# Small operations of the first and last rounds in another order, and the light experts' folds taken from TensorE to ScalarE and VectorE

## Chip, core and metric

One core of one Trainium2 chip runs the whole program. The time is device time of one execution in microseconds (us); lower is better. Before the change: 1422.54 us, the median of three runs (1422.36 to 1423.28).

## What is computed

Two layers of an encoder on 256 tokens of width 1024, in float32. The first layer (dilated attention, memory attention, dense SwiGLU) and the second layer's mixer are not touched by the change. The change is in the last part, a mixture of eight SwiGLU experts of which each token takes two:

```python
for e in range(N_EXPERTS):
    y = y + combine[:, e:e + 1] * _swiglu(t, w_gate[e], w_up[e], w_down[e])
# _swiglu(h, wg, wu, wd) = (silu(h @ wg) * (h @ wu)) @ wd ;  1024 -> 3584 -> 1024
```

## The kernel before

**Precision.** Each float32 weight is used as a rounded part (`hi`, written by ScalarE, ACT, into `HI`) plus a rest (`lo`, the weight less `hi`, written by VectorE, DVE, into `LOD` or `LOE`). Activations are split in the same way. TensorE (PE) multiplies hi by hi, hi by lo and lo by hi.

**Units.** The expert weights come in 336 units of 1 MiB (128 partitions x 2048 floats). Unit k goes through four stations: SyncE (SP) issues its DMA into one of eight raw buffers (six of `RAW`, two `EXTRA`; `load`, line 472), ACT rounds it (`hi_expert`, L820), DVE takes the rest (`lo_expert`, L1405), PE multiplies it. A raw buffer comes free when DVE has done its unit, so SP issues unit k when DVE has finished unit k - 8 (`wait_ge(lo_done, ...)`). A buffer of `HI` comes free when PE has used the unit six before (`used`).

**Heavy and light experts.** The experts are ordered by their number of tokens. Four are heavy: up to 128 tokens fill the columns of the stationary operand, and a unit takes 12 matmuls of 128x512 (three per block). Four are light: up to 64 tokens (`HC`), whose hi part stands in columns 0 to 63 and whose lo part in 64 to 127 of one stationary tile (`XES`, `EHTS`), so that a unit takes 8 matmuls. The product then lies in two halves of the partitions of PSUM, rows 0 to 63 from the hi part and 64 to 127 from the lo part, and the two must be added. This is the fold: ACT copies the bank to SBUF (`light_gate`, L919, into `GS`; `light_up`, L925, into `US`), and PE multiplies the copy by a 0/1 matrix `FOLD` in full float32 and writes the sum back to the bank (`fold_gate`, L2031; `fold_up`, L2035). ACT's silu (`light_silu`, L930) and DVE's product (`light_mult`, L1490) read the folded bank. `fold_y` (L2026) is the like for an expert's result, once per light expert.

**Rounds.** Each expert has seven steps of 512 hidden columns. The main loop has 26 rounds, `for r in range(LAG, HEAVY_STEPS)`, written out by hand once for each engine. A round takes 12 units: heavy gate (0, 1), heavy up (2, 3), light down of the step before (4, 5), light gate (6, 7), light up (8, 9), heavy down (10, 11). On PE a transpose of the hidden values (`hidden_t`, L1908) comes after unit 1 (light) and after unit 6 (heavy). ACT, between the `hi` of its units, does: up copy and silu of the light step, rounding of its transposed hidden values (`light_hidden_hi`, L934), heavy silu (L905), heavy hidden rounding (L909), gate copy. DVE, between the `lo` of its units: `light_mult`, `light_hidden_lo` (L1494), `heavy_mult` (L1478), `heavy_hidden_lo` (L1482). Engines work strictly in their written order. After the loop come 14 units of light steps (units 322 to 335, the last rounds), then the last result's addition and the layer norm.

**The places that the order change touches.** In the first round (`r == LAG`, base unit 10), ACT's `heavy_hidden_hi(1)` waits for a transpose on PE, and the `hi` of units 15 and 16 stand behind it; the like holds for DVE and unit 15. In the last rounds, ACT's `light_hidden_hi(ls - 1)` stands ahead of the `hi` of units END + 2 and END + 3 (324, 325).

Of the kernel before, what the change touches and what calls it, by code (L numbers as in the profile page):

```python
# [5 lines left out]
def hybrid_encoder(nc, t):  # L6
# [57 lines left out]
    with ctx:  # L64
# [117 lines left out]
        def sem(name):  # L182
            return ctx.enter_context(nc.semaphore(name))
# [51 lines left out]
        gs_copied, us_copied = sem("gs_copied"), sem("us_copied")  # L235
        foldg_done, foldu_done = sem("foldg_done"), sem("foldu_done")
        xgd_done, accd_done, xgs_in = sem("xgd_done"), sem("accd_done"), sem("xgs_in")
# [378 lines left out]
        def _(act):  # L616
# [295 lines left out]
            def light_gate(step, done):  # L912

                act.wait_ge(used, U_MOE + done)
                if step == 0:
                    act.wait_ge(accd_done, 16 * (TT + 1))
                else:
                    act.wait_ge(foldg_done, step)
                nc.scalar.activation(GS[:, :], PS[:, 0], ACT.Copy).then_inc(gs_copied, 1)  # L919

            def light_up(step, done):
                act.wait_ge(used, U_MOE + done)
                if step > 0:
                    act.wait_ge(foldu_done, step)
                nc.scalar.activation(US[:, :], PS[:, 1], ACT.Copy).then_inc(us_copied, 1)  # L925

            def light_silu(step):
                act.wait_ge(foldg_done, step + 1)
                act.wait_ge(eh_done, l_event(step))
                nc.scalar.activation(ESIG[:, :], PS[:, 0], ACT.Silu).then_inc(egs_done, 1)  # L930

# [15 lines left out]
            for r in range(LAG, HEAVY_STEPS):  # L947
# [14 lines left out]
                hi_units(b + 2, 3)  # L962
                if r == LAG:
                    heavy_hidden_hi(1)
                    gathered_hi_small(1, 0)
                else:
                    light_hidden_hi(ls - 1)
                heavy_silu(r, b + 2)
                hi_units(b + 5, 1)
                if light_gather(r) is not None:  # L970
                    gathered_hi_small(light_gather(r), 1)
                hi_units(b + 6, 1)
                if heavy_gather(r) is not None:
# [21 lines left out]
            act.wait_ge(used, U_MOE + END)  # L995
            y_out(NE - 2, 2)
            light_hidden_hi(ls - 1)
            hi_units(END + 2, 2)
            light_gate(ls, END + 2)
# [30 lines left out]
        def _(dve):  # L1030
# [449 lines left out]
            def heavy_hidden_lo(step):  # L1480
# [3 lines left out]
                                        ALU.subtract).then_inc(etl_done, 1)  # L1484

            def light_mult(step):
                dve.wait_ge(foldu_done, step + 1)
                dve.wait_ge(egs_done, l_event(step) + 1)
                dve.wait_ge(et_done, l_event(step))
                nc.vector.tensor_tensor(EH[:, :], PS[:, 1], ESIG[:, :], ALU.mult).then_inc(eh_done, 1)  # L1490

            def light_hidden_lo(step):
                dve.wait_ge(eth_done, l_event(step) + 1)
                nc.vector.tensor_tensor(EHTS[:, :, HC:CAP], PS[:, 4].rearrange("p (c s) -> p c s", s=CAP)[:, :, HC:CAP],  # L1494
                                        EHTS[:, :, 0:HC].bitcast(f32), ALU.subtract).then_inc(etl_done, 1)
# [12 lines left out]
            for r in range(LAG, HEAVY_STEPS):  # L1508
                b, ls = base(r), r - LAG
                if r == LAG:  # L1510
                    lo_units(b, 1)
                    heavy_hidden_lo(0)
                    lo_units(b + 1, 2)
                    heavy_mult(1, 8)
                    lo_units(b + 3, 1)
                else:
                    lo_units(b, 2)
                    light_mult(ls - 1)
                    lo_units(b + 2, 2)
                lo_units(b + 4, 1)  # L1520
                if r == LAG:
                    heavy_hidden_lo(1)
                    gathered_lo_small(1, 0)
                else:
                    light_hidden_lo(ls - 1)
                lo_units(b + 5, 1)
                heavy_mult(r, b + 4)
                if light_gather(r) is not None:
                    gathered_lo_small(light_gather(r), 1)
                lo_units(b + 6, 1)  # L1530
                if heavy_gather(r) is not None:
                    gathered_lo_half(2 * heavy_gather(r), 0, 7)
                lo_units(b + 7, 1)
                if mapped(r) is not None:
                    slot_map(mapped(r), mapped(r))
                lo_units(b + 8, 2)
                heavy_hidden_lo(r)
                if heavy_gather(r) is not None:
                    gathered_lo_half(2 * heavy_gather(r), 1, 7)
                lo_units(b + 10, 2)  # L1540
                if mapped(r) is not None:
                    slot_rows(mapped(r))
                if r >= STEPS and light_gather(r + 1) is not None:
                    gathered_lo_small(light_gather(r + 1), 0)
# [31 lines left out]
        def _(pe):  # L1576
# [426 lines left out]

            def light_down(step, up_between=None):

# [4 lines left out]
                for h in range(2):  # L2010
                    if h == 1 and up_between is not None:
                        fold_up(up_between)
                    wh, wl = next_unit(2)
# [9 lines left out]
            def fold_y(n):  # L2023
                pe.wait_ge(y_done, 2 * n + 2)
                for half in range(2):
                    nc.tensor.matmul(PS[:, 5 + half], FOLD[:, :], Y[:, half * PW:(half + 1) * PW], start=True, stop=True  # L2026
                                     ).then_inc(foldy_done, 1)

            def fold_gate(step):
                pe.wait_ge(gs_copied, step + 1)  # L2030
                nc.tensor.matmul(PS[:, 0], FOLD[:, :], GS[:, :], start=True, stop=True).then_inc(foldg_done, 1)  # L2031

            def fold_up(step):
                pe.wait_ge(us_copied, step + 1)
                nc.tensor.matmul(PS[:, 1], FOLD[:, :], US[:, :], start=True, stop=True).then_inc(foldu_done, 1)  # L2035

# [16 lines left out]
            for r in range(LAG, HEAVY_STEPS):  # L2053
# [33 lines left out]
                light_in(4, 1)  # L2087
                fold_gate(ls)
                if ls > 0 and light_of(ls)[1] == 0:
# [7 lines left out]
                heavy_down(r)  # L2097
                fold_up(ls)
            ls = LIGHT_STEPS - LAG
# [5 lines left out]
            light_in(4, 1)  # L2105
            fold_gate(ls)
            light_down(ls - 1)
            fold_up(ls)
            pe.wait_ge(egs_done, l_event(ls) + 1)
# [4 lines left out]
            light_in(4, 1)  # L2114
            fold_gate(ls + 1)
            light_down(ls, ls + 1)
            hidden_t(l_event(ls + 1))
# [152 lines left out]
```

## Time and profile before

| | |
|---|---|
| median of the runs | 1422.54 us |
| the profiled execution, own time | 1423.24 us |
| its span in the trace | 1421.4 us |
| PE busy, share of the span | 1364.3 us, 96% |
| DVE busy | 1123.2 us, 79% |
| ACT busy | 932.0 us, 66% |
| mean rate of all DMA | 316 GB/s |
| mean granted TensorE clock | 0.99 |

PE, DVE, ACT are the engines named above; PEld is PE's loading of stationary operands, POOL is GpSimd, SPq the queue of SyncE. The expert part runs from about 515 us to the end. In the line of 40 slices of the page, DVE stands at about half from slice 1 to 13 and at nine tenths or more from slice 18 on, and the DMA engines stand at nine tenths or more from slice 16 to slice 39. "Granted clock" is the share of TensorE's full speed that the chip gave.

### The profile page before, as it was taken

To read this page: it belongs to the slowest core of one execution; us is meant where nothing else is said; L and a number is where in the kernel's file an instruction comes from. 1 tells how busy PE (TensorE), PEld (TensorE's weight loads), DVE (VectorE), ACT (ScalarE), POOL (GpSimd) and SP (SyncE) were. 2 spreads that over 40 slices of the span, in tenths; PEclk is the share of its full clock that TensorE was granted. 3 is DMA by queue.
4 is the path that set the end of the run, shared out by engine and by line. 5 is a ranking of instruction groups with operands and counts; after the bars stand their busy time and mean duration, and the time that the engine had idled before them with its cause. 6 is when DMAs were issued, how large, how long until landed. Compare 5 with 4: busy or idle time off the path is not lost.

```text
span 1421.4 us, 15846 instructions
## 1 busy us (share of the span) xinstructions
PE 1364.3 (96%) x6116; PEld 1086.9 (76%) x6116; DVE 1123.2 (79%) x868; ACT 932.0 (66%) x775; POOL 55.6 (4%) x42
## 2 busy tenths in 40 slices
PE   8999988999999889999999999999999999999986
PEld 6888866888876778777777777777777777777764
DVE  5444566555457777999999999999899999899976
ACT  5444453444335456887787888787787887878773
POOL 0000001000000000010010010010010001000000
PEclk9999999999999979999999999999999999999999
DMA  9655405555545458999999999999999999999991
GB/s 370 267 180 179 175 30 188 207 181 190 175 164 203 178 220 311 405 407 418 397 399 421 394 407 414 408 401 410 396 406 419 409 395 409 407 403 413 412 377 77
DMA packets 65086, 448.58 MB, mean 316 GB/s; under 512 B 7585, under 2 KB 7729, under 8 KB 12656
## 3 DMA queue, kind: packets, MB, share of 16 engines
q1 hardware_dynamic: 60912, 434.20, 77.4%
q0 software_dynamic: 4096, 13.33, 3.1%
q8 instruction: 50, 0.82, 0.2%
q14 instruction: 28, 0.23, 0.0%
HBM read 441.74 MB, written 6.55 MB: 315 GB/s over the span
## 4 chain that ended last, share of the span: by engine, by line
PE 77%; DVE 18%; ACT 3%; issue 1%; DMA 1%; SPq 0%; ACTq 0%; DVEq 0%
PE PS L1579 19%; PE PS L1581 18%; PE PS L1580 18%; DVE LOE L1405 6%; PE PS L1999 5%; DVE LOD L1405 5%; PE PS L2000 5%; PE PS L2018 2%; PE PS L2019 2%; PE PS L2031 2%; PE PS L2035 1%; PE PS L1587 1%; PE PS L1908 1%; ACT HI L820 1%; DVE LOD L1049 1%
## 5 line engine op out<-in xcount | busy, mean ns | idle before, releaser
L820 ACT ACTIVATE HI<-RAW 128x2048 fp32r<-128x2048 f32 x248 | 462.6, 1917 | 6.2 <-PE PS L1581 6.2
L1405 DVE TENSOR_TENSOR LOD<-RAW,HI 128x2048 fp32r<-128x2048 f32 x124 | 280.4, 2287 | 18.4 <-ACT HI L820 18.3
L1049 DVE TENSOR_TENSOR LOD<-RAW,HI 128x2048 fp32r<-128x2048 f32 x71 | 162.6, 2291 | 159.5 <-ACT HI L622 159.4
L1405 DVE TENSOR_TENSOR LOE<-RAW,HI 128x2048 fp32r<-128x2048 f32 x124 | 279.0, 2285 | 7.2 <-ACT HI L820 7.2
L622 ACT ACTIVATE HI<-RAW 128x2048 fp32r<-128x2048 f32 x71 | 135.9, 1914 | 193.1 <-PE PS L1581 187.9
L1999 PE MATMUL PS<-HI,XES 128*128 128x512 f32 x448 | 184.0, 411 | 12.5 <-DVE LOE L1405 7.9
L1579 PE MATMUL PS<-HI,XEH 128*128 128x512 f32 x448 | 187.5, 418 | 0.0
L1581 PE MATMUL PS<-HI,XEL 128*128 128x512 f32 x448 | 175.2, 391 | 0.0
L820 ACT ACTIVATE HI<-EXTRA 128x2048 fp32r<-128x2048 f32 x82 | 157.3, 1918 | 0.0
L1579 PE MATMUL PS<-HI,XTH 128*128 128x512 f32 (+1 forms) x384 | 147.9, 385 | 3.9 <-DVE XTL L1060 3.9
L1581 PE MATMUL PS<-HI,XTL 128*128 128x512 f32 (+1 forms) x384 | 146.2, 381 | 0.0
L1580 PE MATMUL PS<-LOD,XTH 128*128 128x512 f32 (+1 forms) x384 | 146.1, 381 | 0.0
L1999 PEld LDWEIGHTS PS<-HI,XES 128*128 128x128 f32 x448 | 84.9, 190 | 46.4 <-DVE LOE L1405 23.2
L1405 DVE TENSOR_TENSOR LOD<-EXTRA,HI 128x2048 fp32r<-128x2048 f32 x41 | 93.8, 2287 | 14.0 <-ACT HI L820 13.7
L1579 PEld LDWEIGHTS PS<-HI,XEH 128*128 128x128 f32 x448 | 84.2, 188 | 21.7 <-issue 6.0
L1581 PEld LDWEIGHTS PS<-HI,XEL 128*128 128x128 f32 x448 | 84.1, 188 | 18.3
L1405 DVE TENSOR_TENSOR LOE<-EXTRA,HI 128x2048 fp32r<-128x2048 f32 x41 | 93.7, 2285 | 3.1 <-ACT HI L820 3.1
L1579 PE MATMUL PS<-HI,EHTH 128*128 128x512 f32 x224 | 90.5, 404 | 1.4 <-DVE LOE L1405 1.4
L2018 PE MATMUL PS<-HI,EHTS 128*128 128x512 f32 x224 | 88.8, 397 | 1.9 <-DVE EHTS L1494 1.9
L2000 PE MATMUL PS<-LOE,XES 128*128 128x512 f32 x224 | 89.2, 398 | 0.0
L1580 PE MATMUL PS<-LOE,XEH 128*128 128x512 f32 x228 | 88.9, 390 | 0.0
L2000 PE MATMUL PS<-LOD,XES 128*128 128x512 f32 x224 | 87.8, 392 | 0.0
(249 smaller groups left out, 2196.5 us busy)
## 6 DMA issues: line engine op xcount, KB each, us to landing
RAW<-in_we SPq DMA_DIRECT2D x254, 1024.0 KB, 7.8
EXTRA<-in_we SPq DMA_DIRECT2D x82, 1024.0 KB, 7.9
RAW<-in_w SPq DMA_DIRECT2D x71, 1024.0 KB, 4.9
RAW<-in_w SPq DMA_DIRECT2D x3, 512.0 KB, 8.4
acc_rows<-X POOLq DMA_DIRECT2D x3, 512.0 KB, 4.5
MTF<-in_memt SPq DMA_DIRECT2D x4, 256.0 KB, 6.9
XTF<-in_xt SPq DMA_DIRECT2D x1, 1024.0 KB, 14.1
X<-in_x SPq DMA_DIRECT2D x1, 1024.0 KB, 19.8
```

The costliest lines, as they stand in the source:

```text
L622: nc.scalar.activation(HI[:, u % RD], RAW[:, u % R], ACT.Copy).then_inc(hi_done, 1)
L820: nc.scalar.activation(HI[:, split_slot(o)], raw_buf(n), ACT.Copy).then_inc(hi_done, 1)
L1049: nc.vector.tensor_tensor(LOD[:, u % RD], RAW[:, u % R], HI[:, u % RD].bitcast(f32), ALU.subtract).then_inc(lo_done, 1)
L1405: nc.vector.tensor_tensor(lo_slot(split_slot(o)), raw_buf(n), HI[:, split_slot(o)].bitcast(f32), ALU.subtract).then_inc(lo_done, 1)
L1579: nc.tensor.matmul(out, xh, wh, start=first, stop=False)
L1580: nc.tensor.matmul(out, xh, wl, start=False, stop=False)
L1581: return nc.tensor.matmul(out, xl, wh, start=False, stop=last)
L1999: nc.tensor.matmul(PS[:, bank], XES[:, k0 + i, :], wh[:, i, :], start=(k0 + i == 0), stop=False)
L2000: last = nc.tensor.matmul(PS[:, bank], XES[:, k0 + i, :], wl[:, i, :], start=False, stop=(k0 + i == KC - 1))
L2018: nc.tensor.matmul(PS[:, 5 + half], EHTS[:, 2 * h + i, :], wh[:, i, cols], start=begin, stop=False)
L2019: last = nc.tensor.matmul(PS[:, 5 + half], EHTS[:, 2 * h + i, :], wl[:, i, cols], start=False, stop=end)
L2031: nc.tensor.matmul(PS[:, 0], FOLD[:, :], GS[:, :], start=True, stop=True).then_inc(foldg_done, 1)
```

## The change

Parts of the diff (`act`, `dve` and `pe` are the three engines' programs).

```diff
 # ScalarE
-                    act.wait_ge(foldg_done, step)
-                nc.scalar.activation(GS[:, :], PS[:, 0], ACT.Copy).then_inc(gs_copied, 1)
+                    act.wait_ge(egs_done, l_event(step - 1) + 1)
+                nc.scalar.activation(GS[0:HC, :], PS[HC:CAP, 0], ACT.Copy).then_inc(gs_copied, 1)
...
-                    act.wait_ge(foldu_done, step)
-                nc.scalar.activation(US[:, :], PS[:, 1], ACT.Copy).then_inc(us_copied, 1)
+                    act.wait_ge(eh_done, l_event(step - 1) + 1)
+                nc.scalar.activation(US[0:HC, :], PS[HC:CAP, 1], ACT.Copy).then_inc(us_copied, 1)
...
             def light_silu(step):
-                act.wait_ge(foldg_done, step + 1)
+                act.wait_ge(gsum_done, step + 1)
                 act.wait_ge(eh_done, l_event(step))
-                nc.scalar.activation(ESIG[:, :], PS[:, 0], ACT.Silu).then_inc(egs_done, 1)
+                nc.scalar.activation(ESIG[0:HC, :], GS[0:HC, :], ACT.Silu).then_inc(egs_done, 1)
...
                 if r == LAG:
+                    hi_units(b + 5, 2)
                     heavy_hidden_hi(1)
                     gathered_hi_small(1, 0)
+                    heavy_silu(r, b + 2)
+                    gathered_hi_small(1, 1)
...
+            hi_units(END + 2, 2)
             light_hidden_hi(ls - 1)
-            hi_units(END + 2, 2)
 # VectorE
+            def light_gate_sum(step):
+                dve.wait_ge(gs_copied, step + 1)
+                nc.vector.tensor_tensor(GS[0:HC, :], PS[0:HC, 0], GS[0:HC, :], ALU.add).then_inc(gsum_done, 1)
+
             def light_mult(step):
-                dve.wait_ge(foldu_done, step + 1)
+                dve.wait_ge(us_copied, step + 1)
+                link(nc.vector.tensor_tensor(US[0:HC, :], PS[0:HC, 1], US[0:HC, :], ALU.add))
                 dve.wait_ge(egs_done, l_event(step) + 1)
                 dve.wait_ge(et_done, l_event(step))
-                nc.vector.tensor_tensor(EH[:, :], PS[:, 1], ESIG[:, :], ALU.mult).then_inc(eh_done, 1)
+                nc.vector.tensor_tensor(EH[0:HC, :], US[0:HC, :], ESIG[0:HC, :], ALU.mult).then_inc(eh_done, 1)
...
                 if r == LAG:
+                    lo_units(b + 5, 1)
                     heavy_hidden_lo(1)
                     gathered_lo_small(1, 0)
                 else:
                     light_hidden_lo(ls - 1)
-                lo_units(b + 5, 1)
+                    lo_units(b + 5, 1)
...
-                lo_units(b + 10, 2)
+                lo_units(b + 10, 1)
+                light_gate_sum(ls)
+                lo_units(b + 11, 1)
...
-            lo_units(END + 4, 4)
+            lo_units(END + 4, 2)
+            light_gate_sum(ls)
+            lo_units(END + 6, 2)
             light_mult(ls)
             lo_units(END + 8, 2)
             light_hidden_lo(ls)
-            lo_units(END + 10, 3)
+            lo_units(END + 10, 1)
+            light_gate_sum(ls + 1)
+            lo_units(END + 11, 1)
             light_mult(ls + 1)
+            lo_units(END + 12, 1)
+            light_hidden_lo(ls + 1)
             lo_units(END + 13, 1)
-            light_hidden_lo(ls + 1)
 # TensorE
-            def fold_gate(step):
-                pe.wait_ge(gs_copied, step + 1)
-                nc.tensor.matmul(PS[:, 0], FOLD[:, :], GS[:, :], start=True, stop=True).then_inc(foldg_done, 1)
-
-            def fold_up(step):
-                pe.wait_ge(us_copied, step + 1)
-                nc.tensor.matmul(PS[:, 1], FOLD[:, :], US[:, :], start=True, stop=True).then_inc(foldu_done, 1)
```

All calls of `fold_gate` and `fold_up` are gone (one each per light step, 28 steps). ACT now copies only the lower half's 64 partitions, DVE adds the upper half from PSUM to it, and silu and product read SBUF and work on 64 partitions. `link` makes the next DVE instruction wait for the end of the one given to it. `light_hidden_lo` reads the transposed values in columns 0 to 63 where it read 64 to 127 (the fold had put the sum into both halves). `fold_y` stays.

## Rows read from the trace of the kernel before

**Rows 1.** The page: busy time of each engine, share of the span, instructions.

```profile
PE 1364.3 (96%) x6116; PEld 1086.9 (76%) x6116; DVE 1123.2 (79%) x868; ACT 932.0 (66%) x775; POOL 55.6 (4%) x42
```

**Rows 2.** Stretches: length, busy PE, PEld, DVE, ACT, POOL; clock, DMA share, GB/s.

```profile
530.00:560.00 30.00, 30.00 (x144) 25.01 (x143) 22.96 (x18) 16.24 (x14) 2.14 (x1) 1.00 0.88 325
560.00:600.00 40.00, 39.75 (x176) 31.48 (x176) 36.99 (x24) 34.23 (x25) 0.00 (x0) 1.00 0.94 374
600.00:700.00 100.00, 99.43 (x437) 78.06 (x436) 94.97 (x57) 81.39 (x62) 4.54 (x1) 1.00 1.01 413
...
1100.00:1200.00 100.00, 98.64 (x434) 77.58 (x434) 94.77 (x61) 80.89 (x62) 6.07 (x2) 1.00 1.01 403
```

**Rows 3.** Who waited for whom, 600 to 1360 us: total, times, longest.

```profile
ACT EHTS L934 <- PE PS L1908: 83.7, 21, 4.9
...
DVE LOD L1405 <- ACT HI L820: 25.0, 28, 1.4
...
DVE EH L1478 <- PE PS L1581: 10.0, 21, 0.5
```

**Rows 4.** DVE's timeline in a plain round: start, us, work, idle before it.

```profile
1314.08 0.69 DVE L1478 TENSOR_TENSOR EH<-PS,ESIG 128x512 f32<-128x512 f32 x1 [0.47 <-PE PS L1581]
...
1323.49 0.69 DVE L1482 TENSOR_TENSOR EHTL<-PS,EHTH 128x512 fp32r<-128x512 f32 x1
1324.09 2.29 DVE L1405 TENSOR_TENSOR LOE<-RAW,HI 128x2048 fp32r<-128x2048 f32 x1
1326.29 6.70 DVE L1405 TENSOR_TENSOR LOD<-RAW,HI 128x2048 fp32r<-128x2048 f32 x3
...
1344.50 0.69 DVE L1478 TENSOR_TENSOR EH<-PS,ESIG 128x512 f32<-128x512 f32 x1 [0.47 <-PE PS L1581]
```

**Rows 5.** The chain that ended last: an up fold and a gate fold.

```profile
1362.64 0.86 PE PS L2035 x2
...
1378.23 0.87 PE PS L2031 x2
```

**Rows 6.** Groups by line: busy us, mean ns of one, idle before and its releaser.

```profile
L1490 DVE TENSOR_TENSOR EH<-PS,ESIG 128x512 f32<-128x512 f32 x28 | 19.3, 690 | 8.8 <-PE PS L2035 7.2
```

**Rows 7.** SP's timeline: the issue of units 313 and 314.

```profile
1319.34 2.54 SPq L472 DMA_DIRECT2D RAW<-in_we  x2
```

**Rows 8.** ACT's timeline: the rounding of units 313 and 314.

```profile
1330.90 3.74 ACT L820 ACTIVATE HI<-RAW 128x2048 fp32r<-128x2048 f32 x2
```

**Rows 9.** DMA issues of 1310 to 1345 us: KB each, median us to landing.

```profile
RAW<-in_we SPq DMA_DIRECT2D x10, 1024.0 KB, 7.8
```

**Rows 10.** DVE's timeline in the first round.

```profile
553.62 0.69 DVE L1482 TENSOR_TENSOR EHTL<-PS,EHTH 128x512 fp32r<-128x512 f32 x1 [4.93 <-ACT EHTH L909]
...
561.55 2.29 DVE L1405 TENSOR_TENSOR LOD<-EXTRA,HI 128x2048 fp32r<-128x2048 f32 x1 [1.38 <-ACT HI L820]
```

**Rows 11.** ACT's timeline in the last rounds.

```profile
1362.67 1.27 ACT L843 ACTIVATE Y<-PS,CG 128x512 f32<-128x512 f32 x2 [3.02 <-PE PS L1581]
1367.64 0.38 ACT L934 ACTIVATE EHTS<-PS 128x256 fp32r<-128x256 f32 x1 [3.70 <-PE PS L1908]
1367.92 3.70 ACT L820 ACTIVATE HI<-RAW 128x2048 fp32r<-128x2048 f32 x2
```

**Rows 12.** DVE's timeline in the last rounds.

```profile
1369.85 4.50 DVE L1405 TENSOR_TENSOR LOE<-RAW,HI 128x2048 fp32r<-128x2048 f32 x2 [5.63 <-ACT HI L820]
...
1381.56 2.29 DVE L1405 TENSOR_TENSOR LOD<-EXTRA,HI 128x2048 fp32r<-128x2048 f32 x1 [2.48 <-ACT HI L820]
...
1401.55 0.42 DVE L1494 TENSOR_TENSOR EHTS<-PS,EHTS 128x256 fp32r<-128x256 f32 x1
```

**Rows 13.** The chain that ended last, last rounds: start, us, piece.

```profile
1372.20 0.80 PE PS L1999
1373.00 0.43 PE PS L2000
...
1376.84 0.24 PE PS L1999
...
1404.38 0.23 PE PS L2019
```

More of the change, by code:

```diff
@@ L235, in hybrid_encoder @@
         gs_copied, us_copied = sem("gs_copied"), sem("us_copied")
-        foldg_done, foldu_done = sem("foldg_done"), sem("foldu_done")
+        gsum_done = sem("gsum_done")
         xgd_done, accd_done, xgs_in = sem("xgd_done"), sem("accd_done"), sem("xgs_in")
@@ L963, in _ @@
                 if r == LAG:
+                    hi_units(b + 5, 2)
                     heavy_hidden_hi(1)
                     gathered_hi_small(1, 0)
+                    heavy_silu(r, b + 2)
+                    gathered_hi_small(1, 1)
                 else:
                     light_hidden_hi(ls - 1)
[L968 to L972, printed above, removed]
+                    heavy_silu(r, b + 2)
+                    hi_units(b + 5, 1)
+                    if light_gather(r) is not None:
+                        gathered_hi_small(light_gather(r), 1)
+                    hi_units(b + 6, 1)
                 if heavy_gather(r) is not None:
@@ L1484, in heavy_hidden_lo @@
                                         ALU.subtract).then_inc(etl_done, 1)
+            def light_gate_sum(step):
+                dve.wait_ge(gs_copied, step + 1)
+                nc.vector.tensor_tensor(GS[0:HC, :], PS[0:HC, 0], GS[0:HC, :], ALU.add).then_inc(gsum_done, 1)
             def light_mult(step):
-                dve.wait_ge(foldu_done, step + 1)
+                dve.wait_ge(us_copied, step + 1)
+                link(nc.vector.tensor_tensor(US[0:HC, :], PS[0:HC, 1], US[0:HC, :], ALU.add))
                 dve.wait_ge(egs_done, l_event(step) + 1)
                 dve.wait_ge(et_done, l_event(step))
-                nc.vector.tensor_tensor(EH[:, :], PS[:, 1], ESIG[:, :], ALU.mult).then_inc(eh_done, 1)
+                nc.vector.tensor_tensor(EH[0:HC, :], US[0:HC, :], ESIG[0:HC, :], ALU.mult).then_inc(eh_done, 1)
             def light_hidden_lo(step):
                 dve.wait_ge(eth_done, l_event(step) + 1)
-                nc.vector.tensor_tensor(EHTS[:, :, HC:CAP], PS[:, 4].rearrange("p (c s) -> p c s", s=CAP)[:, :, HC:CAP],
+                nc.vector.tensor_tensor(EHTS[:, :, HC:CAP], PS[:, 4].rearrange("p (c s) -> p c s", s=CAP)[:, :, 0:HC],
                                         EHTS[:, :, 0:HC].bitcast(f32), ALU.subtract).then_inc(etl_done, 1)
@@ L2002, in light_in, with light_down @@
                 last.then_inc(used, 1)
-            def light_down(step, up_between=None):
+            def light_down(step):
                 n, p = light_of(step)
@@ L2010, in light_down @@
                 for h in range(2):
-                    if h == 1 and up_between is not None:
-                        fold_up(up_between)
                     wh, wl = next_unit(2)
@@ L2087, in _ @@
                 light_in(4, 1)
-                fold_gate(ls)
                 if ls > 0 and light_of(ls)[1] == 0:
@@ L2097, in _ @@
                 heavy_down(r)
-                fold_up(ls)
             ls = LIGHT_STEPS - LAG
@@ L2105, in _ @@
             light_in(4, 1)
-            fold_gate(ls)
             light_down(ls - 1)
-            fold_up(ls)
             pe.wait_ge(egs_done, l_event(ls) + 1)
@@ L2114, in _ @@
             light_in(4, 1)
-            fold_gate(ls + 1)
-            light_down(ls, ls + 1)
+            light_down(ls)
             hidden_t(l_event(ls + 1))
```

## The prediction

> **What bounds the kernel now.** I read the page first: PE is busy for 96% of the span, DVE 79%, ACT 66% [rows 1]. That average covers two layers, so I read the busy times by stretch next. From 600 us on, where the rounds run, three resources are full at once: PE 99 of 100 us, DVE 95, and the DMA engines at a share of 1.01 with 403 to 413 GB/s [rows 2]. ACT has room (81). So the first question is which of the three sets the length of a round, the second how far behind the next one stands.
>
> The waits say who is late [rows 3]. DVE waits once per round for ACT's `hi`, 25.0 us in 28 times, which is ACT standing behind the light transpose on PE (83.7 us in all), and once for PE's heavy up matmuls, 0.5 us. No row of that list has ACT waiting for a DMA. The waits trace back to PE: in a plain round PE is the pacemaker. Its length is the distance of two heavy products on DVE, 1344.50 - 1314.08 = 30.42 us [rows 4].
>
> **What the change takes from PE.** Two folds per light step, 0.87 and 0.86 us in the chain [rows 5], together 1.73. PE's work in a plain round falls from 30.42 to 28.69. Over 28 steps that is 48.4 us, and it is the whole gain only if nothing else is full. ACT keeps its five small operations per round; their forms change, their number does not.
>
> **What it gives to DVE.** Back to back, a `lo` takes 2.20 us ((6.70 - 2.29)/2) and a 128x512 operation on PSUM 0.60 (1324.09 - 1323.49) [rows 4]. DVE's work of a plain round now is 12 x 2.20 + 3 x 0.60 + 0.34 (the small `light_hidden_lo`, 0.42 less the same overlap of 0.08) = 28.54; the rest of 30.42, 1.9 us, is waiting. New per light step are two sums of 512 columns, one operand in PSUM. No such sum on 64 partitions is in the trace. The nearest row is the product of 512 columns on 128 partitions, 690 ns [rows 6]; half of that if the time went by partitions is the lower end, the full length the upper one. I take the full length, since these operations stream columns. The gate sum then costs 0.60; the up sum 0.73, since `link` holds the product until the sum has ended (0.69 plus some 0.04). DVE's work becomes 29.87, above PE's 28.69. DVE would be the next pacemaker, at 0.55 us less than now.
>
> Would its waits go? I follow a round with DVE never idle, from the heavy product at 0. Units 6 to 9 are done at 9.4, the heavy rest at 10.0, unit 10 at 12.3. Behind it PE has units 10, 11, 0, 1, 2, 3 at 2.78 us each (12 pieces of some 0.23 [rows 13]) and a transpose of 0.35: 29.0 to 29.4, ahead of the next product at 29.87. The wait of 0.47 goes. The light transpose ends near 23.9, ACT's `hi` of unit 5 is there at 27.0, DVE comes to it at 27.7: the wait of 1.00 goes too, with half a microsecond to spare. Queued behind the new waits: `light_gate_sum` waits for ACT's gate copy, some 4 us old by then; ACT's silu now waits for that sum, and the `hi` of unit 1 stands behind it, ready at 45.3 where DVE wants it at 47.0.
>
> **What the DMA engines allow.** Twelve units are 12.58 MB, and at 413 GB/s [rows 2] they take 30.5 us: as much as the round. I read the share of 1.01 as engines that never rest, so from 600 us on units cannot land earlier than now, whatever the engines behind do. What can be gained once is the stock. Unit 313 is issued at 1319.34 [rows 7], lands 7.8 later by the median of the stretch [rows 9], and ACT takes it at 1330.90 [rows 8]: it lay for 3.8 us, near the least of the round. PE and DVE can run forward until that is zero, 3.8 us, and then ACT waits for DMA. The Trainium skill, DMA: Bandwidth & Descriptors, section Where 436 GB/s comes from, puts the ceiling of the path at 435 GB/s; by it the round's units would take 28.9 us, DMA would not bind, and the first rival's time holds. The trace stays at 413 with the engines full, so I go by the row.
>
> In the first round, DVE waits 4.93 us with unit 15 behind the wait, then takes unit 16 at 561.55 [rows 10]; the share of DMA is 0.88 and 0.94 there [rows 2], so it is starved. The new order does unit 15 some 7 us earlier and unit 16 about 1.3 us earlier (at 560.2, when the heavy product and a small copy, which still wait for PE until 559.7, are done). That moves the landings by 1.3 us; between 0 and 1.4, since the new sums take it back from unit 24 on.
>
> **The last rounds.** ACT ends the result's copies at 1363.94, then waits 3.70 us for a transpose with unit 324 behind the wait; DVE gets it at 1369.85 [rows 11, 12], PE starts at 1372.20 and runs at half clock (pieces of 0.43 in place of 0.23 us, the 1.2 GHz level) until 1376.84 [rows 13]. In the new order, unit 324's `hi` runs at 1363.94, DVE starts on it at 1365.85, 4.0 us earlier. From there on DVE is the path: 12 `lo` 26.4, two gate sums 1.2, two linked pairs 2.66, three small rests 1.02, and a wait of 2.5 before unit 328, which stays (now 2.48 [rows 12]): there ACT's silu waits for the gate sum behind unit 327. Sum 33.8, end 1399.65. PE then has the last unit, 8 pieces, 1.85: end 1401.6. Now it ends after 1401.97 + 3.9 = 1405.9 [rows 12, 13]. The gain is 4.3 us, 2 of it lost if the clock falls in the wait before 328 as well. What follows is untouched.
>
> **Sum.** 4.3 (last rounds) + 3.8 (stock) + 1.3 (first round) = 9.4 us. The profiled execution's own 1423.24 (span 1421.4) becomes 1413.8. It stands 0.7 above the median of 1422.54, so for the median: 1413.1.
>
> **Rivals.**
> *DMA is not the limit.* If its engines do more once issues come earlier, DVE paces: 0.55 us off each of the 24 rounds between 600 and 1340, 13.2, plus 4.3: 1405.0. For it: ACT never waits for a DMA now. Against: the share of 1.01. Chance 0.14.
> *DVE is the bound and keeps its waits, slower than before.* If the 1.00 and the 0.47 do not vanish, a round is 29.87 + 1.47 = 31.34, 0.92 more than now, in 24 rounds 22.1, less 4.3: 1440.3. It decides once DVE idles over 0.55 us per round. For it: my margins are 0.5 us on both waits, and rounds with gathers are less regular. Chance 0.08. A rule of the Trainium skill points this way: Perfetto Trace Analysis, Identifying the Most-Contended Engine, calls matmul busy time a poor measure of how near PE is to its limit and takes weight loading instead, while occupancy is fair for DVE. By it PE has room (78 of 100) and DVE, at 95, is the engine to relieve, so the change loads the wrong one.
> *Only the last rounds gain.* With three resources at their limit, irregular landings may eat the stock: 1422.5 - 4.3 = 1418.2. Chance 0.16.
> *PE's whole 48.4 us come back:* 1374.1, against DVE's sum. Chance 0.01. That the folds stay in some form can't be: the diff deletes both helpers and all calls.
>
> **Numbers.** The forecast has 0.61. The range takes in the first and third rival, a stock of 0 to 5 us and a fallen clock: 1404 to 1419.5; the slower rival and the last one stay outside. A measurement tells this kernel from no change at about 0.2%, 2.8 us, so faster means under 1419.7: 0.61 + 0.14 + 0.01 and most of 0.16, 0.88. Within: 0.05. Slower: 0.07.
>
> **What the profile would show.** No L2031 or L2035 rows; DVE's new sums at 0.69 us; PE near 95 of 100 us in the rounds with more, shorter waits for DVE's `lo`; DVE at 97 or more; DMA share still 1.01 and a rate within 1% of now; ACT's idle before `hi` partly put down to a DMA; median landing near 11 us. In the last rounds unit 324 follows 323 on PE within about 1 us. I am wrong in the main point if the DMA rate in 600 to 1300 rises by over 1%, or if DVE keeps waits of 0.5 us and more per round.

## The result, and the profile after

The changed kernel takes 1404.24 us (median of four runs, 1401.18 to 1406.04) against 1422.91 us before in the same comparison: ratio 0.9858, 95% interval 0.9841 to 0.9874, 18.7 us less. Later, beside the experiments, it was timed again: 1402.36 us against 1424.56, ratio 0.9846 (0.9833 to 0.9860). The forecast of 1413.1 had the direction right, but the gain is about twice what it gave, and the result lies next to the first rival's 1405.0, just inside the range of 1404 to 1419.5, which had been drawn to take that rival in. The profiled execution after took 1401.18 us with a span of 1399.4, against 1423.24 and 1421.4 before: 22.1 us less. One run of the kernel before, in the second group of runs below, took 1640.0 us at a mean clock of 0.788; the ratios are taken without it.

The page first: busy times, and then the shares of the chain that ended last.

```profile
PE 1322.9 (95%) x6004; PEld 1062.6 (76%) x6004; DVE 1151.9 (82%) x924; ACT 939.0 (67%) x775; POOL 56.5 (4%) x42
...
DVE 48%; PE 43%; ACT 5%; issue 3%; DMA 1%; SPq 0%; ACTq 0%; DVEq 0%
```

Against [rows 1], PE lost 41 us, and 112 matmul instructions are gone: 28 light steps with two folds, each of which the profile counts twice. DVE gained 56 instructions and 29 us. Half of the chain is DVE's now.

The stretches after (length, busy PE, PEld, DVE, ACT, POOL; clock, DMA share, GB/s):

```profile
530.00:560.00 30.00, 30.00 (x144) 25.03 (x143) 22.96 (x19) 18.31 (x15) 2.14 (x1) 1.00 0.92 356
560.00:600.00 40.00, 39.69 (x180) 32.17 (x179) 39.93 (x28) 34.60 (x26) 0.00 (x0) 1.00 0.92 360
600.00:700.00 100.00, 96.48 (x433) 76.87 (x432) 99.90 (x63) 81.16 (x62) 4.54 (x1) 1.00 1.01 421
1100.00:1200.00 100.00, 96.28 (x436) 76.98 (x435) 99.25 (x69) 81.21 (x63) 6.07 (x2) 1.00 1.01 412
```

This is the main reading. Beside [rows 2], PE fell from 99 to 96, DVE rose from 95 to 99.9, and the DMA engines moved 421 GB/s where they had moved 413, and 412 where they had moved 403, 2% more, **at the same share of 1.01**. The forecast had taken that share for a ceiling.

DVE's timeline of a plain round after (start, us, work, idle before it in brackets, of which there is none):

```profile
1293.96 0.67 DVE L1481 TENSOR_TENSOR EH<-PS,ESIG 128x512 f32<-128x512 f32 x1
...
1306.16 0.67 DVE L1491 TENSOR_TENSOR GS<-PS,GS 64x512 f32<-64x512 f32 x1
1306.76 6.67 DVE L1408 TENSOR_TENSOR LOD<-RAW,HI 128x2048 fp32r<-128x2048 f32 x3
1313.37 0.67 DVE L1495 TENSOR_TENSOR US<-PS,US 64x512 f32<-64x512 f32 x1
1314.07 0.68 DVE L1498 TENSOR_TENSOR EH<-US,ESIG 64x512 f32<-64x512 f32 x1
1314.68 2.28 DVE L1408 TENSOR_TENSOR LOE<-EXTRA,HI 128x2048 fp32r<-128x2048 f32 x1
...
1323.82 0.68 DVE L1481 TENSOR_TENSOR EH<-PS,ESIG 128x512 f32<-128x512 f32 x1
```

The round is 1323.82 - 1293.96 = 29.86 us, against 30.42 in [rows 4]; the forecast of DVE's work was 29.87. The gate sum moves the next instruction by 0.60 us (1306.76 - 1306.16), the linked up sum by 0.70 (1314.07 - 1313.37; forecast 0.73). The new operations work on 64 partitions and cost what the 128-partition product of [rows 6] costs.

Who waited for whom, 600 to 1340 us after (total, times, longest):

```profile
ACT EHTS L934 <- PE PS L1924: 54.8, 21, 3.3
...
PE PS L1595 <- DVE LOE L1408: 15.2, 22, 1.4
...
ACT ESIG L930 <- DVE GS L1491: 6.6, 18, 0.6
...
DVE LOD L1408 <- ACT HI L820: 3.1, 3, 1.0
ACT HI L820 <- DMA RAW<-in_we: 2.7, 5, 0.6
```

DVE's wait for `hi` was 25.0 us in 28 times [rows 3] and is 3.1 in 3. PE now waits for DVE, and ACT for a load into a `RAW` buffer in a few places: 5 times, 2.7 us in all (two more waits are for an `EXTRA` buffer, 1.1 us).

### The profile page after: what moved, and what is told of

It reads as the page before. It is cut to its first block, busy times and chain, and to the rows that moved or that the text cites. A ratio compares the mean times of both kernels' runs of the same rounds, so it can differ in the third digit from the quotient of the medians.

```text
span 1399.4 us, 15678 instructions
## 1 busy us (share of the span) xinstructions
PE 1322.9 (95%) x6004; PEld 1062.6 (76%) x6004; DVE 1151.9 (82%) x924; ACT 939.0 (67%) x775; POOL 56.5 (4%) x42
## 4 chain that ended last, share of the span: by engine, by line
DVE 48%; PE 43%; ACT 5%; issue 3%; DMA 1%; SPq 0%; ACTq 0%; DVEq 0%
DVE LOE L1408 21%; DVE LOD L1408 16%; PE PS L1595 13%; PE PS L1597 12%; PE PS L1596 12%; ACT HI L820 3%; PE PS L1603 1%; DVE EHTL L1485 1%; DVE EH L1481 1%; DVE EH L1498 1%; DVE GS L1491 1%; DVE US L1495 1%; DVE SM L1135 1%; DVE LOD L1052 1%; DVE EHTS L1502 1%
## 5 line engine op out<-in xcount | busy, mean ns | idle before, releaser
L1595 PE MATMUL PS<-HI,XEH 128*128 128x512 f32 x448 | 177.1, 395 | 0.0
## 6 DMA issues: line engine op xcount, KB each, us to landing
X<-in_x SPq DMA_DIRECT2D x1, 1024.0 KB, 19.6
```

The lines of the kernel that those rows point to most:

```text
L1595: nc.tensor.matmul(out, xh, wh, start=first, stop=False)
```

## Where the time went

The distance from DVE's `lo` of one fixed unit to that of another divides the span. Start of unit 30's `lo` / of unit 318's `lo` / end of the span: 596.98, 1349.51, 1421.4 before and 594.81, 1328.82, 1399.4 after.

| us | up to unit 30 | units 30 to 318 (24 rounds) | unit 318 to the end |
|---|---|---|---|
| before | 597.0 | 752.5 | 71.9 |
| after | 594.8 (-2.2) | 734.0 (-18.5) | 70.6 (-1.3) |
| forecast | -1.3 | -3.8 | -4.3 |

The last rounds gave less than forecast and the middle much more. Of the 18.5 us, 24 plain rounds at 0.56 would give 13.4. The rest lies in the rounds that hold a `fold_y`, which the change left alone. There DVE's products stood so before:

```profile
998.40 0.69 DVE L1478 TENSOR_TENSOR EH<-PS,ESIG 128x512 f32<-128x512 f32 x1 [0.49 <-PE PS L1581]
1021.11 0.69 DVE L1490 TENSOR_TENSOR EH<-PS,ESIG 128x512 f32<-128x512 f32 x1 [1.75 <-PE PS L2035]
1032.50 0.69 DVE L1478 TENSOR_TENSOR EH<-PS,ESIG 128x512 f32<-128x512 f32 x1 [0.47 <-PE PS L1581]
```

and so after, in the same round:

```profile
987.50 0.68 DVE L1481 TENSOR_TENSOR EH<-PS,ESIG 128x512 f32<-128x512 f32 x1
...
1019.21 0.69 DVE L1481 TENSOR_TENSOR EH<-PS,ESIG 128x512 f32<-128x512 f32 x1 [0.32 <-PE PS L1597]
```

34.10 us became 31.71, 2.39 less. Before, DVE stood 1.75 us waiting for the up fold on PE, which stood behind `fold_y`; after, DVE goes on with its own work meanwhile. Over a cycle of seven rounds (from that product to the same one of the next cycle, 1219.00 and 1202.53) 220.60 us became 215.03, 5.57 less: seven times 0.56 are 3.9, and 1.8 more come from that one round. The other six are not all alike: by the same products five of them gave 0.55 to 0.79 and one nothing (31.63 before, 31.68 after). 24 rounds are 3.4 such cycles, 19.1 us, beside 18.5 measured.

The loads tell the same stretch from the other side. The load of unit 30 landed at 587.0 us before and 584.1 after, that of unit 318 at 1338.9 and 1324.1. From the one landing to the other:

| kernel | landings, 30 to 318 | DVE's `lo`, 30 to 318 | unit 30 lay landed | unit 318 lay landed |
|---|---|---|---|---|
| before | 751.8 | 752.5 | 5.1 | 6.3 |
| after | 740.0 | 734.0 | 5.8 | 0.1 |
| one sum more | 752.1 | 750.1 | 6.4 | 4.9 |
| no sums | 739.6 | 730.6 | 6.1 | 0.0 |
| no sums and less on PE | 739.5 | 731.2 | 4.4 | 0.0 |

("Lay landed" is the time between a unit's landing and ACT's start on it; the last three kernels are described below.) So of the 18.5 us after, 11.8 came because the units landed faster, and the rest because DVE outran the landings and used up the stock of landed units that had stood from the first rounds on.

## Experiments

Differences are of medians, each with the kernel before on the same chip (1424.32, 1423.67 and 1424.56 us in the three groups of runs). The two theories in the expectations: **A**, DVE paces the round after the change and the DMA engines had room; **B**, the DMA engines pace it.

**The folds alone** (moved to ACT and DVE as in the change, with the old order of the first and last rounds; parts of the diff):

```diff
                 if r == LAG:
-                    hi_units(b + 5, 2)
                     heavy_hidden_hi(1)
...
+            light_hidden_hi(ls - 1)
             hi_units(END + 2, 2)
-            light_hidden_hi(ls - 1)
...
-            lo_units(END + 12, 1)
+            lo_units(END + 12, 2)
             light_hidden_lo(ls + 1)
-            lo_units(END + 13, 1)
```

> Folds moved as in the change, but the first and last rounds in the order of before. Theory A (DVE paces the rounds of the changed kernel, the DMA engines are no limit): the rounds' gain stays whole, unit 318 is reached some 19 us earlier than before, and only the last rounds lose their 3 to 4 us: 0.988 to 0.990 of before. Theory B (my prediction: the DMA engines cap the rounds, and the gain comes from the order and from the stock of landed units): at most 4 us under before, 0.997 or more.

Measured: 1407.20 us, ratio 0.9877 (0.9862 to 0.9892), 17.1 less. Units 30 to 318: 734.1 us, as in the changed kernel; unit 318 to the end: 73.9, 2.0 more than before. The middle's gain belongs to the folds, whole.

**The order alone** (the kernel before with the new order, folds left on PE; parts of the diff):

```diff
                 if r == LAG:
+                    hi_units(b + 5, 2)
                     heavy_hidden_hi(1)
...
+            hi_units(END + 2, 2)
             light_hidden_hi(ls - 1)
-            hi_units(END + 2, 2)
...
+            lo_units(END + 12, 1)
+            light_hidden_lo(ls + 1)
             lo_units(END + 13, 1)
-            light_hidden_lo(ls + 1)
```

> Only the first and last rounds in the new order, folds still on PE. Theory A: PE still paces at 30.42 us a plain round, so only the first and last rounds gain, 4 to 6 us: 0.996 to 0.997 of before, and the waits of PE in the last rounds are shorter. Theory B: the same last rounds, plus 1.3 us of earlier landings that PE can't use: the same number, so this run tells only the share of the order.

Measured: 1420.66 us, ratio 0.9975 (0.9965 to 0.9984), 3.7 less. Units 30 to 318: 753.0, unchanged; unit 318 to the end: 66.7, 5.2 less. In the first round the order alone gives 0.2 us (unit 6 to unit 30: 70.0 against 70.2), with the folds moved 1.5 (68.1 against 69.6). In sum the two parts, 17.1 + 3.7 = 20.8, lie beside the 18.7 and 22.2 of the changed kernel. In the last rounds they do not simply add: folds 2.0 more and order 5.2 less would be 3.2 less, and the changed kernel has 1.3.

**No sums** (the changed kernel without the adding of the upper halves in light gate and up; DVE's work of a round falls by 1.3 us):

```diff
-                nc.vector.tensor_tensor(GS[0:HC, :], PS[0:HC, 0], GS[0:HC, :], ALU.add).then_inc(gsum_done, 1)
+                pass
...
-                link(nc.vector.tensor_tensor(US[0:HC, :], PS[0:HC, 1], US[0:HC, :], ALU.add))
```

> The changed kernel without its two sums on DVE (the upper halves are left out, 28 gate sums and 28 up sums less). DVE's work of a plain round falls from 29.87 to 28.54 us, PE's stays 28.69. Theory A: the round falls toward 28.7 and the kernel by up to 1.2 x 24 = 28 us under the changed one (about 1376). Theory B': the DMA engines at 421 GB/s are at their limit in the changed kernel, 12.58 MB a round are 29.9 us, so the time stays within 3 us of the changed kernel's and ACT waits for DMA in place of DVE for ACT.

Measured: 1397.72 us, ratio 0.9816 (0.9802 to 0.9829), 26.6 less. Units 30 to 318: 730.6, only 3.4 less than with the sums, where 24 x 1.3 = 31 had been DVE's share. What stopped it shows in the waits, 600 to 1320 us:

```profile
ACT HI L820 <- DMA RAW<-in_we: 28.3, 52, 1.8
```

and the stretches:

```profile
600.00:700.00 100.00, 96.63 (x438) 78.29 (x437) 96.78 (x57) 81.78 (x63) 12.38 (x2) 1.00 1.01 420
700.00:800.00 100.00, 96.62 (x433) 76.88 (x432) 95.20 (x62) 84.52 (x67) 15.10 (x3) 1.00 1.01 409
```

ACT waits for a load 52 times, and the rate is 420, that of the changed kernel. So there is a ceiling; in stretches of plain rounds it stands at 420 to 421 GB/s and not at 413. It was not reached from the start: all but two of the 52 waits come after 950 us. Up to there the stock of landed units was being used, and the plain rounds took 29.56 us, more than DVE's work of 28.54, with hardly a wait for a load.

**No sums and less on PE** (the same, and heavy gate and up without the product of the activations' `lo` by the weights' `hi`):

```diff
-                    last = three(PS[:, bank], XEH[:, k0 + i, :], XEL[:, k0 + i, :], wh[:, i, :], wl[:, i, :],
-                                 k0 + i == 0, k0 + i == KC - 1)
+                    nc.tensor.matmul(PS[:, bank], XEH[:, k0 + i, :], wh[:, i, :], start=(k0 + i == 0), stop=False)
+                    last = nc.tensor.matmul(PS[:, bank], XEH[:, k0 + i, :], wl[:, i, :], start=False,
+                                            stop=(k0 + i == KC - 1))
```

> The kernel without sums on DVE (as e3), and without the lo-by-hi product of the heavy gate and up panels on PE (16 matmuls less per round, 3.6 us of PE). PE's work is then 25.1 us a plain round, DVE's 28.54, both under the 29.9 that 12.58 MB take at 421 GB/s. If the DMA engines cap e3 and nearly cap the changed kernel: within 3 us of e3 (0.979 to 0.983 of before), rate again 420 to 421 GB/s in plain stretches. If e3 was held by PE (28.69 and its waits): 8 us and more under e3, and a rate above 425.

Measured: 1395.00 us, ratio 0.9790 (0.9777 to 0.9804). Units 30 to 318: 731.2, as with "no sums". Its first plain rounds take 28.6 to 28.7 us, so it was PE that had held "no sums" at 29.56 there. The waits, 600 to 1300 us:

```profile
ACT HI L820 <- DMA RAW<-in_we: 66.7, 112, 2.3
```

and a stretch:

```profile
600.00:700.00 100.00, 91.80 (x395) 68.99 (x393) 98.20 (x57) 84.96 (x65) 15.89 (x2) 1.00 1.02 417
```

With PE at 92, ACT waiting for a load 112 times and the middle not a microsecond shorter, only the transfers are left to pace it. Its landings take 739.5 us from unit 30 to unit 318, those of the changed kernel 740.0: the changed kernel's transfers, too, run at their limit through the whole middle. The gain over "no sums" (2.7 us by the medians, 5.3 by the profiled spans) lies in the main ahead of unit 30, which is 4.7 us earlier.

**One sum more** (a third sum of the same kind on DVE, ahead of the gate sum):

```diff
                 dve.wait_ge(gs_copied, step + 1)
+                link(nc.vector.tensor_tensor(ESIG[0:HC, :], PS[0:HC, 0], GS[0:HC, :], ALU.add))
```

> The changed kernel with one more sum of 64x512 on DVE per light step, linked to the next, 0.73 us each. Theory A: DVE paces, each of the 28 steps costs the full 0.73, 20 us in all: about 1424, 1.001 of before. Theory B: DVE has room behind the DMA engines, less than half of that: under 1414.

Measured: 1424.06 us, ratio 0.9999 (0.9990 to 1.0008): 19.8 us above the median of the changed kernel's first comparison, close to 28 x 0.70 = 19.6. DVE has no slack, and each added sum is paid in full. The rate fell back to 413 GB/s (600 to 700) and 403 (1100 to 1200) at a share of 1.01: the very numbers of [rows 2], in a kernel that DVE alone paces. They were the demand, not the supply. And its units still lie landed for 4.9 us at unit 318, where the changed kernel has none left.

**A third fold** (the kernel before, with the gate fold done twice on PE):

```diff
                 pe.wait_ge(gs_copied, step + 1)
+                nc.tensor.matmul(PS[:, 0], FOLD[:, :], GS[:, :], start=True, stop=True)
```

> The kernel before with the gate fold done twice (28 more full float32 matmuls, 0.86 us each). Theory A (PE paces the rounds of before, the DMA engines have room that their share of 1.01 does not show): the full 28 x 0.86 = 24 us, 1.017 of before; the DMA rate in plain rounds falls from 413 toward 402 GB/s while the share still reads 1.00 or 1.01. Theory B (the share of 1.01 at 413 GB/s means engines that never rest, the stock of landed units is a cushion): the landings stay where they are, so up to the cushion of 3.8 us or so is added: below 1.006.

Measured: 1447.08 us, ratio 1.0156 (1.0142 to 1.0171): 23.4 more by the medians and 22.2 by the ratio, where 28 x 0.86 are 24. PE paced the kernel before. The stretches:

```profile
600.00:700.00 100.00, 99.62 (x435) 77.87 (x434) 92.61 (x56) 79.49 (x61) 4.54 (x1) 1.00 1.00 401
...
1000.00:1100.00 100.00, 98.53 (x424) 75.84 (x423) 90.29 (x56) 79.32 (x61) 6.71 (x2) 1.00 0.99 393
```

The DMA share still reads 0.99 to 1.00 at 393 GB/s.

**More on PE** (the changed kernel with four matmuls more per light step, whose result is overwritten):

```diff
                 wh, wl = next_unit(4)
+                if k0 == 0 and bank == 0:
+                    for i in range(4):
+                        nc.tensor.matmul(PS[:, bank], XES[:, 0, :], wh[:, 0, :], start=True, stop=True)
```

> The changed kernel with four 128x512 matmuls more per light step on PE (0.23 us each, 0.91 in all, 25.5 us over 28 steps; the result is the same). PE's work of a plain round becomes 29.6 us, still under DVE's 29.87. Theory A: at most 5 us more than the changed kernel (0.986 to 0.990 of before). If PE still sets part of the rounds: 12 us and more, 0.994 and up.

Measured: 1405.46 us, ratio 0.9866 (0.9850 to 0.9882). PE got some 26 us more work (28 x 4 x 0.23; its busy time on the page rises by 15.4) and is busy 98 of 100 us, with DVE as in the changed kernel:

```profile
600.00:700.00 100.00, 97.86 (x445) 79.46 (x444) 99.90 (x64) 83.34 (x63) 4.54 (x1) 1.00 1.01 420
```

Units 30 to 318 take 735.3 us, 1.3 more than in the changed kernel. PE's room after the change is real: of some 22 us of work put into these 24 rounds, 1.3 are paid.

**The rest behind the last unit** (the changed kernel, with the last `light_hidden_lo` where it was before):

```diff
-            lo_units(END + 12, 1)
+            lo_units(END + 12, 2)
             light_hidden_lo(ls + 1)
-            lo_units(END + 13, 1)
```

> The changed kernel, but with the last light rest on DVE behind unit 335 again (the order of before at that place). If the 2.5 us between the last down matmul and the final sum are the branch of PE's sequencer on the number of passes (3.6 us, hidden behind matmuls in the kernel before), then here PE has 16 matmuls in place of 8 behind DVE's last operation, 1.9 us more, but the branch is hidden again: the end is the same within 0.5 us, and the idle before PE's final sum falls from 2.5 to some 0.5 us. If the 2.5 us have another cause (the load of the sums, for one), they stay, and the time is 2 us more.

Measured: 1403.77 us, ratio 0.9856 (0.9837 to 0.9875): the same as the changed kernel. Its use is in what it shows of the end (below).

**The gate sum one unit earlier** in the last rounds:

```diff
-            lo_units(END + 4, 2)
+            lo_units(END + 4, 1)
             light_gate_sum(ls)
-            lo_units(END + 6, 2)
+            lo_units(END + 5, 3)
```

> The changed kernel, with one gate sum of the last rounds ahead of unit 327 on DVE in place of behind it. If DVE's wait of 2.50 us before unit 328 comes from ACT's silu waiting for that sum with the unit's rounding behind it, the wait goes and the kernel gains about 2.5 us (0.998 of the changed one, 0.984 of before). If that wait is set by PE's matmuls of unit 325 (the up copy) it stays: no gain.

Measured: 1399.42 us, ratio 0.9827 (0.9812 to 0.9842), 24.3 less than before, 4.3 more gain than the kernel of the last paragraph on the same chip. Its timeline on DVE in the last rounds:

```profile
1351.24 0.67 DVE L1491 TENSOR_TENSOR GS<-PS,GS 64x512 f32<-64x512 f32 x1
...
1354.42 2.29 DVE L1408 TENSOR_TENSOR LOD<-EXTRA,HI 128x2048 fp32r<-128x2048 f32 x1 [0.31 <-ACT HI L820]
```

The wait ahead of unit 328 was 2.50 us in the changed kernel and is 0.31 here. Unit 318 to the end takes 67.4 us instead of 70.6, 3.2 less where 2.5 were expected: the later wait of 0.57 us is gone with it (below).

**The pair split** (that, and the up sum one unit ahead of the product, so that nothing waits for its end; part of the diff):

```diff
-                    lo_units(b, 2)
+                    lo_units(b, 1)
+                    light_up_sum(ls - 1)
+                    lo_units(b + 1, 1)
                     light_mult(ls - 1)
```

> e7 (gate sum of the last rounds earlier), and DVE's up sum put one unit ahead of the light product, so that the product no longer waits for the sum's end: 0.13 us less per light step on DVE. Theory A alone (DVE paces to the end): 3.6 us under e7, about 0.980 of before. With the DMA cap that e3 suggests (a stock of landed units that is used up near unit 250): a gain over e7 of 1 to 3 us, since e3, with 1.33 us less on DVE, reached unit 318 only 3.4 us earlier.

Measured: 1397.93 us, ratio 0.9817 (0.9802 to 0.9833), beside 1402.36 for the changed kernel on the same chip: 4.4 less. Units 30 to 318: 732.3, 1.7 less than 734.0, where 24 x 0.1 us of pause between sum and product are 2.4; ACT waits for a DMA 14 times, 6.4 us in all (600 to 1300). It has the lowest median here of the kernels that compute everything, but its interval overlaps that of the kernel before it, and the profiled executions have it no faster (spans 1396.0 and 1395.4): what it gains in the middle it gives back in part behind unit 318, 68.5 us against 67.4. Of the 1 to 3 us expected over that kernel, the ratios show 1.4, within their intervals.

## Why the prediction was wrong in size

**What bounds the kernel before: PE, shown.** A third fold cost 22 to 23 us of 24. PE's weight loading stood at 78 of 100 all the while [rows 2], from which the second rival had read room on PE.

**What goes to DVE: right.** 29.87 us forecast, 29.86 measured; the full length and not half of it, and both waits gone.

**What the DMA engines allow: the step that failed.** It read the share of 1.01 as engines that never rest, made 413 GB/s their limit and concluded that units cannot land earlier than before. They did: the landings of units 30 to 318 took 740.0 us where they had taken 751.8. A term of 0 in the sum was 11.8. Over the kernels of this study the share reads:

| kernel | who paces | GB/s, 600 to 700 us | share |
|---|---|---|---|
| a third fold | PE | 401 | 1.00 |
| before | PE | 413 | 1.01 |
| one sum more | DVE | 413 | 1.01 |
| changed | DVE | 421 | 1.01 |
| no sums | PE here, DMA after 950 us | 420 | 1.01 |
| no sums and less on PE | DMA | 417 | 1.02 |

A share that does not move while the rate goes from 393 to 421 says nothing about room. The Trainium skill says as much, in Perfetto Trace Analysis, section Identifying the Most-Contended Engine: for DMA one is to judge by the bandwidth used and not by occupancy, as sixteen engines make occupancy misleading. This case agrees (393 to 421 GB/s at 0.99 to 1.01), and the prediction took from that section the sentences on PE and DVE and passed over this one. The engines' rate by slices (0.9 us each) already told it in the trace of before, 1310 to 1345 us:

```profile
GB/s 421 431 440 421 403 412 421 412 431 431 318 365 384 281 365 403 421 412 421 431 440 421 431 421 421 393 440 431 412 449 412 403 440 440 412 440 403 403 421 431
```

and after, 1290 to 1325 us, with the issues (KB each, median us to landing):

```profile
GB/s 431 431 393 412 440 421 440 431 384 431 421 431 431 412 403 449 403 449 412 403 431 421 431 412 412 412 449 403 431 421 403 431 412 421 412 393 440 440 412 421
...
RAW<-in_we SPq DMA_DIRECT2D x10, 1024.0 KB, 12.5
```

Before, there is a stretch of five slices down to 281; outside it the mean was 422 already. After, the hole is gone. In this late stretch a unit lands 12.5 us after its issue, against 7.8 [rows 9]. That long queue is not what the full rate needs: from 600 to 700 us the changed kernel moved the same 421 GB/s with

```profile
RAW<-in_we SPq DMA_DIRECT2D x29, 1024.0 KB, 8.4
```

and "no sums" has 15.4 us at 421. The landing time grows over the changed kernel's rounds because DVE frees buffers faster than they are filled, so that more and more of the eight stand issued and fewer lie landed. Why the engines report themselves busy through the hole, no trace here shows.

With 421 GB/s, twelve units need 29.9 us in a plain round, which is DVE's 29.86. Over all 24 rounds, some of which run at lower rates (412 GB/s from 1100 to 1200 us), the landings need about 740 us and DVE took 734.0. So DVE paces (one sum more costs its full price), but it does so out of the stock, which is empty as the rounds end, and right behind stand the transfers ("no sums" gains 3.4 us in the middle where DVE had freed 31). With more rounds of this kind the transfers would pace the changed kernel too; that is worked out from these distances and was not run.

The rule weighed in that step, the 435 GB/s that the Trainium skill, DMA: Bandwidth & Descriptors, section Where 436 GB/s comes from, gives for the ports into SBUF, would have given 28.9 us and so the first rival; it errs on the other side, since no stretch of 100 us here is above 422. The Trainium skill's HBM Reference, section Specifications (TRN2), puts a core that streams alone at about 425; the 420 to 421 lie 1% below it.

**The stock: right in kind, too small, and used more slowly.** The forecast had 3.8 us, used until ACT waits for loads. It was used, as the table above shows: DVE's 734.0 us against landings of 740.0 make 6.0, where before DVE's 752.5 lay 0.7 above its landings. But with landings faster than forecast it lasted all 24 rounds, so that ACT's waits for a load come to only 3.8 us (2.7 for `RAW`, 1.1 for `EXTRA`), all from about 1100 us on.

**The first rival: its mechanism, and a term that it lacked.** DVE paces, as it said, and 13.2 us is about what the rounds gave without `fold_y`. The 1.8 us in each of the three rounds with it, 5.5 in all, were missed by the forecast and the rival alike: both took the plain round for all, while [rows 3] already had 25.0 us of waits in 28 times, over the 24 that one per round would make. That its 1405.0 lies within 1 us of the 1404.24 is in part luck: it was 5.3 us short in the middle, had nothing for the first round (2.2 measured at unit 30), and 3.0 us too much in the last ones.

**Rival "keeps its waits": out.** The margins of 0.5 us held: 3 waits for `hi` of 3.1 us in all are left, with 3 of 1.6 us at other buffers.

**First round: 1.3 forecast.** Unit 16 comes at 559.95 (forecast 560.2, before 561.55):

```profile
548.98 2.29 DVE L1408 TENSOR_TENSOR LOD<-RAW,HI 128x2048 fp32r<-128x2048 f32 x1 [0.42 <-ACT HI L820]
...
558.75 0.69 DVE L1481 TENSOR_TENSOR EH<-PS,ESIG 128x512 f32<-128x512 f32 x1 [4.25 <-PE PS L1597]
...
559.95 2.28 DVE L1408 TENSOR_TENSOR LOD<-EXTRA,HI 128x2048 fp32r<-128x2048 f32 x1
```

Unit 15 now runs ahead of the heavy rest, in the time in which DVE used to wait. At unit 30 the whole change has 2.2 us, of which the order is worth 1.5 beside moved folds and 0.2 alone.

**Last rounds: 4.3 forecast, 1.3 measured.** On ACT and DVE after:

```profile
1342.04 1.27 ACT L843 ACTIVATE Y<-PS,CG 128x512 f32<-128x512 f32 x2 [2.86 <-PE PS L1597]
1343.19 3.71 ACT L820 ACTIVATE HI<-RAW 128x2048 fp32r<-128x2048 f32 x2
```

```profile
1345.14 4.49 DVE L1408 TENSOR_TENSOR LOE<-RAW,HI 128x2048 fp32r<-128x2048 f32 x2 [0.52 <-ACT HI L820]
...
1357.46 2.29 DVE L1408 TENSOR_TENSOR LOD<-EXTRA,HI 128x2048 fp32r<-128x2048 f32 x1 [2.50 <-ACT HI L820]
...
1368.58 2.29 DVE L1408 TENSOR_TENSOR LOE<-RAW,HI 128x2048 fp32r<-128x2048 f32 x1 [0.57 <-ACT HI L820]
...
1377.44 2.27 DVE L1408 TENSOR_TENSOR LOD<-RAW,HI 128x2048 fp32r<-128x2048 f32 x1
```

The 3.70 us wait of [rows 11] is gone and DVE starts 1.95 us after ACT, as worked out. Its path is 1379.71 - 1345.14 = 34.6 us against 33.8: the 2.50 was foreseen, and the 0.57 ahead of `1368.58` only as a risk: "2 of it lost if the clock falls in the wait before 328 as well". It did fall. PE waited 3.37 us up to 1359.90, and then

```profile
1360.00:1364.00 4.00, 4.00 (x12) 3.14 (x13) 3.96 (x4) 2.83 (x2) 0.00 (x0) 0.62 1.00 417
```

the granted clock was 0.62, with pieces of 0.43 us in the chain, that is the 1.2 GHz level; ACT's gate copy, the next `hi` and DVE's `1368.58` stand behind these matmuls. In the kernel with the gate sum one unit earlier, the clock is 1.00 in the same window and the wait is gone. The rest was lost behind it. The chain at the end after:

```profile
1381.66 0.23 PE PS L2033
1381.89 2.53 issue
1384.42 1.12 PE PS L2140 x2
```

and before:

```profile
1405.74 0.23 PE PS L2019
1405.97 0.50 issue
1406.47 1.12 PE PS L2139 x2
```

Between the last unit and the final addition PE waited 0.50 us and now waits 2.53. There stands a branch on the number of passes, which takes PE's sequencer 3.36 us before and 3.61 after. Before, the sequencer reached it with 16 matmuls of the last two units still queued, since both stood behind the last small rest; after, unit 334 is through by then and only eight are. "The order alone", which has the same order at this place and the folds on PE, waits as long:

```profile
1400.64 2.64 issue
```

With the rest put back behind both units the wait is gone:

```profile
1378.05 1.59 issue
1379.64 0.42 DVE EHTS L1502
...
1380.60 0.43 PE PS L2032
...
1385.38 0.23 PE PS L2032
1385.60 0.86 PE PS L2139 x2
```

That kernel was no faster, since the rest then came later (an entry of 1.59 us in its chain ahead of it) and, in the profiled execution, the last units ran in part at half clock, pieces of 0.43 us at the 1.2 GHz level, which helped to cover the branch. So 2.0 of the missing 3.0 us are the branch and 0.6 the new wait; the remainder lies in terms of tenths. "What follows is untouched", said the forecast: it had followed the engines' work, not the instructions between. The Trainium skill, Runtime: NRT & Kernel Launch, section Instruction fetch mechanics, names one cause of such a hold: a taken branch whose target lies outside the two pages held must first fetch its page by DMA. No run here tells that apart from other costs of a branch.

**The profile's signs.** As foreseen: no fold rows, sums at 0.67 to 0.69 us, PE near 96, DVE at 97 or more, DMA share at 1.01. Otherwise: the rate rose by 2%, which the forecast had named as what would make it wrong; the landing time is not one number, 8.4 us at 600 to 700, 12.5 at 1290 to 1325 and 10.4 over 600 to 1300, where the forecast had 11; unit 324 follows 323 on PE after 1.4 us, not within 1.

Left open: the changed kernel's runs lie near 1402 and near 1406 us, with mean clocks of 0.989 to 0.991 and 0.987 to 0.988, and of the higher ones there is no trace. Differences of under 2 us between kernels are therefore read from the distances within one trace only.

## What to carry to other kernels

Do not read room from a DMA queue's busy share. Look at its rate slice by slice, and at how long units lie landed before they are used, early and late in the run: 5 to 6 us at both ends was room (before), a shrinking time was a queue at its limit although hardly anyone waited for it yet (after). Price work moved from a pacing engine to another by the other's full sum of work, and count the special rounds apart: whatever else stood on the first engine's path in them is relieved as well. When small work is put ahead of the last unit, look at what the next engine's sequencer still has queued, for a branch is free only behind enough queued work, and put small operations that release another engine ahead of long ones (one unit earlier was worth 3.2 us here within the traces).

## What the runs showed of the hardware

- Sixteen DMA engines read 0.99 to 1.02 busy at 393 to 421 GB/s. A queue of 1 MiB loads moved 420 to 421 GB/s in stretches of plain rounds, whether a load landed 8.4 or 15.4 us after its issue.
- A sum of 512 columns on 64 partitions takes DVE 0.67 to 0.69 us, the same as the product of 512 columns on 128 partitions (0.67 to 0.69).
- The branch behind the last unit holds PE's sequencer for 3.36 to 3.73 us in the traces of before, after, "the order alone" and "the rest behind the last unit". With eight matmuls of 0.23 us queued, 2.53 and 2.64 us of that are bare; with sixteen, 0.50, or none where eight of them ran at half clock.
- After a wait of 3.37 us PE's granted clock was 0.62 in the next 4 us.
